# Expert weights read as 16 KB runs, the up projection row by row into four banks, splits three pieces ahead

### Which function is being tuned?

```python
def expert_block(args):                      # one block of 128 gathered rows, one expert
    e, xb = args
    hu = xb @ w_up[e] + b_up[e]              # 1024 -> 2048
    g = jnp.minimum(hu[:, :D_FF], SWIGLU_LIMIT)
    lin = jnp.clip(hu[:, D_FF:], -SWIGLU_LIMIT, SWIGLU_LIMIT)
    glu = g * jax.nn.sigmoid(SWIGLU_ALPHA * g)
    return ((lin + 1.0) * glu) @ w_down[e] + b_down[e]   # 1024 -> 1024
```

### What was edited?

The weight rows are dealt to partitions differently: partition p takes rows 8p to 8p+7 of an expert's matrix, so that a 2 MB transfer reads one run of 16 KB per partition, where it read runs of 2 KB (up) and 4 KB (down). A piece of the up projection then holds one row per partition with all 2048 columns, and feeds four banks at once, which all end with the eighth piece; the hidden layer is done in one go after it. To match the rows, the columns of the normed rows and of the hidden rows are written in strides of eight. The ring of seven banks becomes three rings of four (up), two (down) and two (turns and tables); the bank kept for the tables is gone. Splits run three pieces ahead, and GpSimd takes every fourth piece. The branching stage for further rows is changed likewise (not shown).

```diff
+    def rows8(key, w, q):
+
+        items.append((key, lambda slot: [(slot[:, :], w.rearrange("(p r) n -> p (r n)", p=128)[:, 4096 * q:4096 * q + 4096])]))
...
     for e in range(NE + 1):
         if e < NE:
-            for q, c0 in enumerate((0, 1024, 512, 1536)):
-                kcols(("e", e, q), io["exp_w_up"][e], c0, c0 + 512)
+            for q in range(4):
+                rows8(("e", e, q), io["exp_w_up"][e], q)
         if e:
             for q in range(2):
-                kcols(("e", e - 1, 4 + q), io["exp_w_down"][e - 1][512 * q:512 * q + 512, :], 0, 1024)
+                rows8(("e", e - 1, 4 + q), io["exp_w_down"][e - 1], q)
...
-    sg_, sl_, ss_ = ms[2:5]
+    sg_, sl_, ss_ = ms[2:4], ms[4:6], [C("dwa", 0, 512), rstd]
     vq, vq2 = ms[4], ms[5]
-    pm = Ring(banks[0:7])
-    tb = banks[7]
-    rings.append(pm)
+    pu, pd, pm = Ring(banks[0:4]), Ring(banks[4:6]), Ring(banks[6:8])
+    rings += [pu, pd, pm]
     NP = 12 * NE
...
     def on_pool(n):
-        return n % 6 == 5
+        return n % 4 == 3
...
+    def by8(x, hf):
+
+        return x[:, :].rearrange("p (j c) -> p j c", j=8)[:, :, 64 * hf:64 * hf + 64]
+
+    def of8(x):
+        return x[:, :].rearrange("p (c j) -> p j c", j=8)
 
     def new_tables(e):
         n = 8 * (e // 8) + 8 + 2 * (e % 8)
         return [n, n + 1] if e % 8 < 4 and n < NE else []
+
+    def up_cols(q):
+
+        c0 = 1024 * (q % 2) + 512 * (q // 2)
+        return slice(c0, c0 + 512)
...
-    def pe_table(e, n):
-        if n % 8 == 0 and n:
-            e.wait_ge(*on("m.idx", n // 8 - 1))
-        e.wait_ge(*on("m.hot", n))
-        for blk in range(NB):
-            ins = mm(e, tb[:, 2 * (n % 8):2 * (n % 8) + 2], hot[n % 2][:, blk_(blk)], vals[:, blk, n, :], blk == 0, blk == 3)
-        ins.then_inc(up("m.tab", n), 1)
+    def pe_tables(e, ns):
+
+        b, was = pm.take(("tab", ns[0]), [("m.idx", ns[-1])])
+        room(e, was)
+        for c, n in enumerate(ns):
+            e.wait_ge(*on("m.hot", n))
+            for blk in range(NB):
+                ins = mm(e, b[:, 2 * c:2 * c + 2], hot[n % 2][:, blk_(blk)], vals[:, blk, n, :], blk == 0, blk == 3)
+            ins.then_inc(up("m.tab", n), 1)
 
...
-        for hf in range(2):
-            for gl in range(2):
-                q = 2 * hf + gl
-                b, was = pm.take(("up", 4 * n + q), [("m.g" if gl == 0 else "m.l", 2 * n + hf)])
-                room(e, was)
-                c0 = 1024 * gl + 512 * hf
-                mm(e, b[:, :], selb[:, n:n + 1].to_broadcast([96, 128]), bsp[:, c0:c0 + 512], True, False)
-                for pc in range(2):
-                    p = up_at(n) + 2 * q + pc
-                    wh = whi[p % 4][:, :].rearrange("p (k n) -> p k n", k=4)
-                    wl = wlo[p % 4][:, :].rearrange("p (k n) -> p k n", k=4)
-                    e.wait_ge(*on(*lo(p)))
-                    for k in range(4):
-                        ins = three(e, b[:, :], xs[:, 1024 * pc:1024 * pc + 1024], k, wh[:, k, :], wl[:, k, :], False,
-                                    pc == 1 and k == 3)
-                    ins.then_inc(up("m.pc", p), 1)
+        bs = []
+        for q in range(4):
+            b, was = pu.take(("up", 4 * n + q), [("m.g" if q % 2 == 0 else "m.l", 2 * n + q // 2)])
+            room(e, was)
+            mm(e, b[:, :], selb[:, n:n + 1].to_broadcast([96, 128]), bsp[:, up_cols(q)], True, False)
+            bs.append(b)
+        for k in range(8):
+            p = up_at(n) + k
+            e.wait_ge(*on(*lo(p)))
+            for q in range(4):
+                c = up_cols(q)
+                ins = three(e, bs[q][:, :], xs[:, 1024 * (k // 4):1024 * (k // 4) + 1024], k % 4, whi[p % 4][:, c],
+                            wlo[p % 4][:, c], False, k == 7)
+            ins.then_inc(up("m.pc", p), 1)
...
-        for n in range(8):
-            pe_table(e, n)
+        pe_tables(e, range(8))
         pe_turn_x(e, 0)
         for n in range(NE):
             pe_up(e, n)
-            for k in new_tables(n):
-                pe_table(e, k)
+            if new_tables(n):
+                pe_tables(e, new_tables(n))
             if n + 1 < NE:
...
         act_turn_x(e, 0)
-        act_piece(e, 0)
-        act_piece(e, 1)
+        for p in range(3):
+            act_piece(e, p)
         for n in range(NE):
+            for pc in range(8):
+                act_piece(e, up_at(n) + pc + 3)
             for hf in range(2):
-                for pc in range(4):
-                    act_piece(e, up_at(n) + 4 * hf + pc + 2)
-                if n or hf:
-                    e.wait_ge(*on("m.act", 2 * n + hf - 1))
+                if n:
+                    e.wait_ge(*on("m.act", 2 * n + hf - 2))
                 e.wait_ge(*on("m.g", 2 * n + hf))
-                act(e, ss_[:, :], sg_[:, :], ACT.Sigmoid, scale=1.702).then_inc(up("m.sig", 2 * n + hf), 1)
+                act(e, ss_[hf][:, :], sg_[hf][:, :], ACT.Sigmoid, scale=1.702).then_inc(up("m.sig", 2 * n + hf), 1)
...
         for pc in range(4):
-            act_piece(e, down_at(n) + pc + 2)
+            act_piece(e, down_at(n) + pc + 3)
...
-    def dve_index(e, n):
-        if n % 8 != 7:
-            return
-        x = n // 8
-        bv = tb[:, 0:16].rearrange("p (e a) -> p e a", a=2)
-        e.wait_ge(*on("m.tab", n))
-        e.tensor_copy(iv[:, 8 * x:8 * x + 8, 0], bv[:, :, 0]).then_inc(v.up(), 1)
-        ts(e, iv[:, 8 * x:8 * x + 8, 1], bv[:, :, 1], 4096.0, ALU.add).then_inc(up("m.idx", x), 1)
+    def dve_index(e, ns):
+        bv = pm.at(("tab", ns[0]))[:, 0:2 * len(ns)].rearrange("p (e a) -> p e a", a=2)
+        e.wait_ge(*on("m.tab", ns[-1]))
+        e.tensor_copy(iv[:, ns[0]:ns[-1] + 1, 0], bv[:, :, 0]).then_inc(v.up(), 1)
+        ts(e, iv[:, ns[0]:ns[-1] + 1, 1], bv[:, :, 1], 4096.0, ALU.add).then_inc(up("m.idx", ns[-1]), 1)
...
-    def dve_half(e, n, hf, bg, bl, pg, pl, name):
-
-        k = 2 * n + hf
-        e.wait_ge(*on(name + "pc", pg))
-        ts(e, sg_[:, :], bg[:, :], 7.0, ALU.min).then_inc(up(name + "g", k), 1)
-        e.wait_ge(*on(name + "pc", pl))
-        ts(e, sl_[:, :], bl[:, :], 7.0, ALU.min, -7.0, ALU.max).then_inc(up(name + "l", k), 1)
-        e.wait_ge(*on(name + "l", k))
-        stt(e, sl_[:, :], sl_[:, :], 1.0, sg_[:, :], ALU.add, ALU.mult).then_inc(v.up() if name == "m." else ov.up(), 1)
-        e.wait_ge(*(v.last() if name == "m." else ov.last()))
-        e.wait_ge(*on(name + "sig", k))
-        tt(e, ac[:, 512 * hf:512 * hf + 512], sl_[:, :], ss_[:, :], ALU.mult).then_inc(up(name + "act", k), 1)
+    def dve_hidden(e, n, bs, last, name, w):
+
+        e.wait_ge(*on(name + "pc", last))
+        for hf in range(2):
+            ts(e, sg_[hf][:, :], bs[2 * hf][:, :], 7.0, ALU.min).then_inc(up(name + "g", 2 * n + hf), 1)
+            ts(e, sl_[hf][:, :], bs[2 * hf + 1][:, :], 7.0, ALU.min, -7.0, ALU.max).then_inc(up(name + "l", 2 * n + hf), 1)
+        for hf in range(2):
+            e.wait_ge(*on(name + "l", 2 * n + hf))
+            stt(e, sl_[hf][:, :], sl_[hf][:, :], 1.0, sg_[hf][:, :], ALU.add, ALU.mult).then_inc(w.up(), 1)
+        for hf in range(2):
+            e.wait_ge(*w.last())
+            e.wait_ge(*on(name + "sig", 2 * n + hf))
+            tt(e, by8(ac, hf), of8(sl_[hf]), of8(ss_[hf]), ALU.mult).then_inc(up(name + "act", 2 * n + hf), 1)
...
-        dve_piece(e, 0)
-        dve_piece(e, 1)
+        for p in range(3):
+            dve_piece(e, p)
         for n in range(NE):
             for k in new_tables(n):
                 dve_hot(e, k)
-            for hf in range(2):
-                for pc in range(4):
-                    dve_piece(e, up_at(n) + 4 * hf + pc + 2)
-                if n:
-                    e.wait_ge(*on("m.hT", 2 * n - 1))
-                p = up_at(n) + 4 * hf
-                dve_half(e, n, hf, pm.at(("up", 4 * n + 2 * hf)), pm.at(("up", 4 * n + 2 * hf + 1)), p + 1, p + 3, "m.")
+            for pc in range(8):
+                dve_piece(e, up_at(n) + pc + 3)
+            if n:
+                e.wait_ge(*on("m.hT", 2 * n - 1))
+            dve_hidden(e, n, [pu.at(("up", 4 * n + q)) for q in range(4)], up_at(n) + 7, "m.", v)
             if n == 14:
                 dve_overflow_list(e)
-            for k in new_tables(n):
-                dve_index(e, k)
+            if new_tables(n):
+                dve_index(e, new_tables(n))
...
         for pc in range(4):
-            dve_piece(e, down_at(n) + pc + 2)
+            dve_piece(e, down_at(n) + pc + 3)
...
         for pc in range(4):
-            pool_piece(e, down_at(n) + pc + 2)
+            pool_piece(e, down_at(n) + pc + 3)
```

More of the change, by code:

```diff
@@ L1238, in pe_turn_h @@
             room(e, was)
-            e.wait_ge(*on("m.act", 2 * n + hf))
+            e.wait_ge(*on("m.act", 2 * n + 1))
             for k in range(4):
@@ L1244, in pe_down @@
     def pe_down(e, n):
-        b0, was0 = pm.take(("o0", n), [("m.oA", n)])
-        b1, was1 = pm.take(("o1", n), [("m.oV", n)])
```

(61 more changed lines are left out.)

### What did one profiled run look like?

How to read it: one execution, slowest core, us unless ns; L and a number is a source line. 1 busy time by engine, 2 the same in 40 slices (tenths; PEclk the granted TensorE clock), 3 DMA queues, 4 the chain that set the end, 5 groups by cost and what they waited for, 6 DMA issues and landing times.

```text
span 3477.2 us, 34886 instructions
## 1 busy us (share of the span) xinstructions
PE 3026.2 (87%) x13175; PEld 2269.8 (65%) x13175; DVE 2123.0 (61%) x2994; ACT 1429.5 (41%) x1804; POOL 624.4 (18%) x275
## 2 busy tenths in 40 slices
PE   3987997699999979999999718989999989799998
PEld 2446764577777767777777515866667767566776
DVE  4245632698899889998888623375444434644433
ACT  1133221366666656666666402333233223423331
POOL 0203300132333323233233210100000200000002
PEclk7995558699999999999999856987799999868999
DMA  6222202389999979999999641121001321200121
GB/s 222 73 86 73 97 1 83 139 320 340 339 337 334 335 278 336 329 336 342 339 342 327 236 174 47 64 73 49 25 30 55 110 97 62 73 25 25 49 73 49
DMA packets 250420, 584.67 MB, mean 168 GB/s; under 512 B 7952, under 2 KB 19216, under 8 KB 249584
## 3 DMA queue, kind: packets, MB, share of 16 engines
q1 hardware_dynamic: 235568, 531.91, 42.9%
q0 software_dynamic: 13040, 41.30, 3.2%
q10 hardware_dynamic: 1616, 8.82, 0.6%
HBM read 565.23 MB, written 25.69 MB: 170 GB/s over the span
## 4 chain that ended last, share of the span: by engine, by line
PE 56%; DVE 22%; ACT 8%; issue 7%; DMA 6%; POOL 0%; ACTq 0%; DVEq 0%; POOLq 0%; SPq 0%
PE ps L149 53%; DVE t_wl L153 9%; ACT t_wh L169 5%; DMA t_w<-in_exp_w_up 5%; PE ps L2074 2%; DVE t_ms L161 2%; DVE t_ms L157 1%; DVE t_a L161 1%; DVE t_xt L153 1%; DVE t_cst L153 1%; DMA t_yl<-yrd 1%; ACT L169 1%; ACT t_a L169 1%; DMA t_xT<-in_xT 1%; ACT t_s L169 1%
## 5 line engine op out<-in xcount | busy, mean ns | idle before, releaser
L149 PE MATMUL ps<-t_wh,t_xt 128*128 128x512 f32 x3168 | 1058.4, 407 | 88.2 <-DVE t_wl L153 66.7
L153 DVE TENSOR_TENSOR t_wl<-t_w,t_wh 128x2048 fp32r<-128x2048 f32 x330 | 821.1, 2537 | 91.7 <-ACT t_wh L169 91.7
L149 PEld LDWEIGHTS ps<-t_wh,t_xt 128*128 128x128 f32 x3168 | 598.7, 189 | 256.7 <-issue 51.0
L169 ACT ACTIVATE t_wh<-t_w 128x2048 fp32r<-128x2048 f32 x396 | 731.1, 1917 | 24.6 <-PE ps L149 12.6
L149 PE MATMUL ps<-t_wl,t_xt 128*128 128x512 f32 x1584 | 625.6, 395 | 0.0
L153 POOL TENSOR_TENSOR t_wl<-t_w,t_wh 128x2048 fp32r<-128x2048 f32 x66 | 347.5, 5265 | 551.6 <-ACT t_wh L169 551.6
L149 PE MATMUL ps<-t_hh,t_ph 128*128 128x512 f32 x800 | 326.2, 408 | 31.8 <-DVE t_hl L153 24.9
L149 PEld LDWEIGHTS ps<-t_wl,t_xt 128*128 128x128 f32 x1584 | 299.3, 189 | 65.9
L149 PE MATMUL ps<-t_hl,t_ph 128*128 128x512 f32 x800 | 320.4, 400 | 0.0
L149 PE MATMUL ps<-t_hh,t_pl 128*128 128x512 f32 x800 | 319.9, 400 | 0.0
L153 POOL TENSOR_TENSOR t_pl<-t_w,t_ph 128x1024 fp32r<-128x1024 f32 (+1 forms) x32 | 75.5, 2358 | 1170.4 <-ACT t_ph L169 1170.4
(11 more groups left out here) (371 smaller groups left out, 4190.9 us busy)
## 6 DMA issues: line engine op xcount, KB each, us to landing
t_w<-in_exp_w_up SPq DMA_DIRECT2D x132, 2048.0 KB, 9.1
t_w<-in_exp_w_down SPq DMA_DIRECT2D x66, 2048.0 KB, 9.3
t_w<-in_w_in SPq DMA_DIRECT2D x27, 2048.0 KB, 7.5
t_w<-in_ada_w SPq DMA_DIRECT2D x12, 2048.0 KB, 7.9
t_w<-in_w_out SPq DMA_DIRECT2D x6, 2048.0 KB, 7.5
t_yl<-yrd POOLq DMA_DIRECT2D x16, 512.0 KB, 7.9
t_w<-in_cmp_w SPq DMA_DIRECT2D x4, 2048.0 KB, 7.9
xd<-t_xT ACTq DMA_DIRECT2D x2, 2048.0 KB, 6.3
```

What stands on the lines that cost most here:

```text
L149: return e.matmul(out, lhsT, rhs, start=start, stop=stop, skip_group_check=True)
L153: return e.tensor_tensor(out, a, b, op)
L169: return e.activation(out, a, f, bias=bias, scale=scale, accum_out=acc)
```

### How fast was the old version?

| | |
|---|---|
| median time | 3480.95 us (3480.54 to 3481.46) |
| profiled execution | 3478.98 us, span 3477.2 us |
| TensorE matmul busy | 3026.2 us (87%) |
| VectorE busy | 2123.0 us (61%) |
| ScalarE busy | 1429.5 us (41%) |
| GpSimd busy | 624.4 us (18%) |
| DMA moved | 584.67 MB, mean 168 GB/s |
| chain that ended last | PE 56%, DVE 22%, ACT 8%, issue 7%, DMA 6% |

### Faster or slower?

The edit cost 3.9% of the run time.

The changed kernel takes 3611.17 us (median; 3610.0 to 3629.36) against 3480.74 us: ratio 1.0388, 95% interval 1.0371 to 1.0404, 130 us slower. Its profiled execution took 3611.75 us, span 3610.0 us.

What follows compares the result with a forecast made beforehand. TensorE was taken to bound the stage. Experts without tables (20) gain 16 us, those with tables (12) lose 73, in sum 57 us slower: 3540 us, range 3465 to 3590, chance of faster 0.20.

Steps and rivals of the forecast that it cites:

- the bank of the tables: Experts with tables: the next turn's second half waits for the table's bank until VectorE has read the table, at 10.1 us.
- The expert with new tables: Each of the 12 experts with tables was to take 45.2 us, 73 us lost over the twelve.
- The stop: In experts with tables, TensorE was to stand 9.2 us for the table's bank.
- bare work: An expert's 148 matmuls and 16 transposes on TensorE, when nothing holds them, were to take 34.5 us in all.
- the 20 experts without new tables: Each was to take 38.3 us, with 16 us gained over the twenty.
- wait for the fourth down piece: Experts without tables: GpSimd has the piece ready near 13.1 us, TensorE has work for 9.3, so 3.8 us of wait.
- The clock: After the table stop the granted clock was to fall to 0.50, costing about 1.5 us more per expert with tables.
- 19 in 4 us: Pace taken for TensorE's matmuls and transposes in an expert when nothing holds them.
- the 4.6 that the prediction had left over: TensorE's waits per expert in the kernel before, about 4.6 us of the expert's 39.1 us.
- The longer runs: Weight reads in longer runs speed up a transfer that seldom ends a wait; ScalarE waits for weights only 2.1 us in 300.
- The start of the hidden block: VectorE first finishes the split three ahead, so the clamp and gate block starts 1.9 us past the up projection.
- its two combines: In VectorE's clamp and gate block of 7.7 us, the two combines were to take 1.78 us each.

### Why was the prediction right in its direction and wrong in its size?

The forecast was 57 us slower, 3540 us with 3590 us as the upper end. The kernel came out 130 us slower, at 3611 us.

**The main cause is GpSimd's splits, which are slow and make VectorE stand.** The change raised GpSimd's share from two pieces per expert to three. In the changed kernel with the tables read earlier, lowering it from three pieces to one took the time from 3570.1 to 3496.3 us, which is 74 us of the 130 lost. Put alone into the kernel before, the raise from two pieces to three took 3596.5 us against 3480.8 us, 116 us of loss. But in the new order it is not the raise that counts: with the old share of two pieces the changed kernel, tables read earlier, still took 3564.7 us, only 5 us less. So the larger share is enough for most of the loss in the old order, and the new order loses nearly as much already with the old share.

A split on GpSimd takes 4.9 us where VectorE needs 2.28 us, and VectorE's own split, begun during it, hardly gets further until it ends: with the raise alone in the kernel before, 89 such splits took 5.29 us at the median, and each ended 2.15 us after GpSimd's. So the share takes no load off VectorE. It makes GpSimd's pieces 2.6 us longer and holds up the piece behind each; which of the two costs more was not separated.

**The second cause is the bank of the tables.** It was foreseen: with a ring of two banks the second half of the next turn waits until VectorE has done the hidden block and read the table. Reading the table ahead of the block, nothing else changed, took 41 us off (3611.2 to 3570.1 us). Along this path the loss is 41 us of tables, 74 of GpSimd's splits and 15 that stay open; undone in another order it would be divided otherwise, since a stop that is removed uncovers the next one.

The expert with new tables was put at 45.2 us and took 46.7, and that is near by luck. The stop was put at 9.2 us and measured 6.4 to 7. The table was read 8.5 us after the up projection instead of 10.1, because the block took 6.1 us instead of 7.7, and TensorE first had the tables' own matmuls to do, 1.84 us that the prediction did not count. The stop put too long made up in part for bare work and a clock put too low, as in the other experts.

**The step that failed is the 20 experts without new tables.** The prediction let them gain 16 us: 34.5 us of bare work and 3.8 us of wait for the fourth down piece, 38.3 us each. They took 42.2, against 39.6 before, and lost 2.6 x 20 = 52 us. The wait itself was right. In one expert of the kernel after, ScalarE was done with the piece 7.5 us after the up projection, GpSimd 12.7 us, and TensorE ran out of work at 9.4 us, put at 7.8, 13.1 and 9.3; an expert's gaps came to 3.8 us at the median. Two terms beside it were wrong.

- The clock was put at nothing here; the prediction charged it to the long stops of the tables alone. These experts worked 4.1 us each at half clock on average, which loses about 1.9 us (an estimate, from 0.70 us for three matmuls at full clock and 1.28 us at half).
- The bare work was put at 34.5 us; three experts with no more than 0.3 us of gaps, in a variant of the changed kernel in which GpSimd took the second and the eighth up piece, took 36.8 to 37.2. The prediction read "19 in 4 us" as a pace for matmuls and turns alike. But a stretch counts every instruction that reaches into it: at full clock three matmuls take 0.70 us, so 148 of them fill 34.5 us alone, and the 16 turns come on top. In the kernel before, too, the waits were 2.6 us per expert and not the 4.6 that the prediction had left over. From TensorE's timeline of the kernel after:

```profile
1429.05 0.63 PE L149 MATMUL ps<-t_wh,t_xt 128*128 128x512 f32 x2
1429.52 0.39 PE L149 MATMUL ps<-t_wl,t_xt 128*128 128x512 f32 x1
1429.75 0.63 PE L149 MATMUL ps<-t_wh,t_xt 128*128 128x512 f32 x2
```

The prediction also saw GpSimd's share only as one late piece, and never asked what a split on GpSimd does to VectorE.

**The clock.** Between the first and the last output copy, with gaps over 0.15 us and the clock's records of the trace added up, TensorE stood 158 us instead of 81 and worked 132 us at half clock instead of 4. Three matmuls that take 0.70 us at full clock took 1.28 us there, so about 58 of the added 128 us are lost, beside 77 us more of standing (an estimate; matmul ends are modelled, and the two overshoot the 119 us by which the stretch grew). In the kernel before, gaps of 0.3 to 1.5 us left the clock at 1.00; its one record at 0.50 stands beside the one long stop of 16 us. With the larger share put into that kernel there were more gaps, of 0.6 to 1.8 us, and again the clock fell only at the long stop. In the new order the lateness is gathered into one gap of 3 to 7 us per expert, and after each of these the clock fell to 0.50, its lower level of 1.2 GHz, for a while.

**What was right.** The longer runs: alone in the kernel before they gave 3480.7 us against 3480.1 us, no difference. The wait for the fourth down piece, as said. The start of the hidden block: 2.6 us after the up projection at the median, put at 1.9. Its length was not: 6.1 us, put at 7.7, because its two combines, put at 1.78 us each, took 0.68.

**What the explanation tried first and lost.** That it would be enough to take the fourth down piece out from behind the hidden block. Rounding that piece before the sigmoids, nothing else changed, made it 3688.8 us; rounding and splitting it before the block, with a single piece on GpSimd, 3505.9 us against 3496.3 with the piece left behind it. Each time the wait went elsewhere.

**What stays open.** Why the new order loses so much with the old share of two pieces (3564.7 us) was only argued. There the block began 3.6 us after the up projection on average, with one piece 2.3 us; in the place looked at, the second down piece, split by GpSimd just before the block, holds up VectorE's last split ahead of it. TensorE's stop for the fourth down piece was 3.6 us at the median, with one piece 2.2 us, and less of the work was done at half clock. That fits, but how many pieces GpSimd takes and which ones were not separated. Nor were the block in one go, the rings of banks and the third piece ahead tried one by one, and the kernel before was not tried with a share of one. So whether the remaining 15 us (3496.3 against 3481.4 us) are the new order's cost is not shown.

### What carries over to other kernels?

Handing work to an idle engine pays only if it does not stand in the way of the engine that it relieves: read the mean time of the same instruction on the relieved engine before and after, since 2.54 us became 2.85 us here, and 2.28 us is what it takes undisturbed. When a wait is removed and the time grows, look for where the next piece waits, and vary the supposed cause by itself, both in the kernel before and in the kernel after: here the same step of GpSimd's share was worth 116 us in the one and 5 us in the other. A helper ring that is shared by two uses makes one wait for the other's reader, so follow each bank to who frees it.

### What did the runs show of the hardware?

VectorE's instructions with two inputs from SBUF, begun while GpSimd splits, stand until it is done; those that read PSUM do not. In the kernel before, VectorE's timeline beside a GpSimd split from 1443.73 to 1449.38 us:

```profile
1444.87 0.68 DVE L157 TENSOR_SCALAR t_ms<-ps 128x512 f32<-128x512 f32 x1
1446.50 0.69 DVE L157 TENSOR_SCALAR t_ms<-ps 128x512 f32<-128x512 f32 x1 [0.96 <-PE ps L149]
1447.23 2.70 DVE L161 SCALAR_TENSOR_TENSOR t_ms<-t_ms 128x512 f32<-128x512 f32 x1
1449.96 0.69 DVE L153 TENSOR_TENSOR t_ac<-t_ms 128x512 f32<-128x512 f32 x1
```

The clamps from PSUM keep their 0.68 us; the combine ends 0.55 us after GpSimd and takes 2.70 us. The mean of 1.78 us that the prediction took for it came of this waiting; left alone it takes 0.69 us there and 0.68 in the kernel after. The Trainium skill, "SBUF — State Buffer", section "Who interferes with whom", says that a VectorE instruction with two SBUF inputs contends with a GpSimd instruction that reads SBUF, that the port pair they share is an exclusive lock, and that the order of issue decides who blocks. The trace agrees where VectorE came second (5.29 us instead of 2.28); where GpSimd's split began just after VectorE's, it was GpSimd's that stretched, to 8.81 us in the run that split the second up piece there.

The hidden rows' products, read and written in strides of eight, take 1.15 us on average in 1400 to 1700 us, where the plain ones took 0.69 us.
